# Spreading a 1 x 1024 norm weight over 128 partitions: TensorE with one row, or with all 128 rows of which 127 are zero

## The chip, the core and the metric

The kernel runs on one core of a Trainium2 chip. The metric is the device time of one execution in microseconds, given as the median of several runs. Before the change it is 1381.42 us (three runs, 1381.4 to 1382.62).

## What is computed

Two transformer blocks run one after the other on 256 rows of width 1024: first a block with three mixers, a cross attention and a squared-ReLU feed-forward, then two layers of attention between gated feed-forwards. Only the first lines matter here: the input rows are normalised, scaled by a weight row `g`, and multiplied by `w_in`.

```
def rms_norm(x, g):
    xf = x.astype(jnp.float32)
    y = xf * lax.rsqrt(jnp.mean(xf * xf, axis=-1, keepdims=True) + EPS)
    return (y * g.astype(jnp.float32)).astype(x.dtype)
...
        h = rms_norm(x, pre_mix_g[l])
        z = h @ w_in[l]
```

## The kernel before, in words

The 256 rows are held as two tiles `t` of 128 partitions, and a row's 1024 columns as two halves `b` of 512. The weight matrices stream from HBM in chunks of 1 MB through seven raw buffers, all issued by SP in one order; ACT rounds each chunk to a high part, DVE subtracts to get a low part, and TensorE (PE) forms every product from three partial products. Each engine runs one fixed program; semaphores alone order the engines among each other. A plan of words per stage (`PLAN`) sets the order of the bulk of the work and is not touched.

The change lies in the start-up, before the first word of the plan:

- SP issues the two row tiles of `x` (L564), then the first chunks of `w_in` (L485), then what comes next (L497 and on).
- ACT issues two small transfers of its own: the 4 KB row of the first norm's weight into one partition of `t1` (L934), and the 128 x 128 identity (64 KB) into `tab` (L935). Then it waits for constants (L936), loads an activation table (L937), and squares half of each `x` tile as it lands (L708).
- POOL fills a row of 128 ones in `vv` (L588) and three small constants (L589 to L591). Later it turns sums of squares into inverse roots (L609, L610).
- DVE fills the tile `busy` with ones (L1083), does its half of the squares (L1087), and forms the normalised rows `t1 = x * rstd * gain` half by half (L1022, four instructions), where `gain` for this first norm is read from two PSUM banks.
- PE runs filler products on `busy` (`keep_busy`, L1777), then spreads the weight row over 128 partitions: two matmuls whose stationary operand is the row of ones and whose moving operand is half of the weight row, one row each (L1784). After the identity has landed it runs filler again, transposes the normalised rows four 128 x 128 squares at a time (`turn`, L1402), runs filler a third time, and begins the first product (L1592, L1597, L1600).

ACT copies each turned half out of PSUM (L714) and, between the two halves of tile 0 and those of tile 1, rounds the first half of the first weight chunk (L690); the first product waits for all four copies. `t1` is used as scratch afterwards, so the weight row's place there is overwritten by the normalised rows.

An fp32 matmul or filler stands as two MATMUL instructions in the trace, a transpose as one.

Of the kernel before, what the change touches and what calls it, by code (L numbers as in the profile page):

```python
# [14 lines left out]
P = 128  # L15
# [236 lines left out]
def build(nc, w, table, out):  # L252
    with ExitStack() as ctx:
        def sb(name, shape, dt=F32):
            return ctx.enter_context(nc.sbuf_tensor(name, shape, dt))

        def sem(name):
            return ctx.enter_context(nc.semaphore(name))
# [8 lines left out]
        t1 = sb("t1", [P, TT, D])  # L267
# [6 lines left out]
        vv = sb("vv", [P, TT, D])  # L274
# [55 lines left out]

        end_sum, end_root = sb("end_sum", [P, TT]), sb("end_root", [P, TT])

        first_gain, ones = t1[0:1, 0, :], vv[0:1, 0, 0:P]
        busy = prob[:, 0, 0:P]
        mem_rows = big[:, CH:2 * CH].rearrange("p (t d) -> p t d", t=TT)

        ps = ctx.enter_context(nc.psum_tensor("ps", [P, 8, 512], F32))
# [7 lines left out]
        first_gain_in, ident_in, ones_set, gain_rows, first_hi, first_lo = (  # L345
            sem(n) for n in ("first_gain_in", "ident_in", "ones_set", "gain_rows", "first_hi", "first_lo"))
# [12 lines left out]
            sem(n) for n in ("column_low_sums_out", "column_sums_done", "column_gates_scaled", "late_scale_set"))  # L359
        scale_spread, scale_turned, scale_out = (sem(n) for n in ("scale_spread", "scale_turned", "scale_row_out"))  # L360
        end_sum_set, end_root_set = sem("end_sum_set"), sem("end_root_set")
        busy_set, first_sq = sem("busy_work_set"), sem("first_squares_by_vector")
        s_ready, m_ready, e_ready, p_ready, t_ready, pt_ready, o_ready, o_hi, o_lo = (
            sem(n) for n in ("scores_ready", "max_ready", "exp_ready", "prob_ready", "probT_turned", "probT_ready",
# [10 lines left out]
        def linker(eng, link_sem):  # L375

            count = [0]

            def link(ins):
                count[0] += 1  # L380
                ins.then_inc(link_sem, 1)
                eng.wait_ge(link_sem, count[0])
            return link
# [68 lines left out]
        def norm_at(word):  # L452
# [10 lines left out]
        pre_gains = [w["pre_mix_g"][0], w["mem_g"][0], w["pre_x_g"][0], w["pre_ffn_g"][0]] + [  # L463
            w["norm_g_2"][layer, j] for layer in range(2) for j in (0, 2, 4)]
# [120 lines left out]
        @block.gpsimd  # L585
        def _(pool):
            link = linker(pool, pool_link)
            pool.memset(ones, 1.0).then_inc(ones_set, 1)  # L588
            pool.memset(minus_half[:, :], -0.5).then_inc(const_set, 1)  # L589
            pool.memset(eps_col[:, :], EPS).then_inc(const_set, 1)  # L590
            pool.memset(conv_in[:, :, 0:30], 0.0).then_inc(const_set, 1)  # L591
# [77 lines left out]
        def _(act):  # L669
# [261 lines left out]
                                 up_bank(kind, b, t)[:, 0:P * len(tiles)].rearrange("p (k s) -> p k s", k=len(tiles))  # L931
                                 ).then_inc(hid_hi, 1)

            act.dma_start(first_gain, pre_gains[0]).then_inc(first_gain_in, 16)  # L934
            act.dma_start(tab[:, 0:P], table[:, 0:P]).then_inc(ident_in, 16)  # L935
            act.wait_ge(const_set, 2)  # L936
            act.activation(lam[:, 6:7], eps_col[:, 0:1], ACT.Square)  # L937
            squares(0, x, lambda t, b: act.wait_ge(x_in[t], 16))
# [28 lines left out]
        def _(dve):  # L967
# [57 lines left out]
            def turned_lo(n, t, dst, halves=(0, 1)):  # L1025
                for b in halves:
                    dve.wait_ge(h_hi, 4 * n + 2 * t + b + 1)
                    part = (slice(None), slice(4 * b, 4 * b + 4), slice(t * P, (t + 1) * P))
                    dve.tensor_tensor(dst[1][part], turn_bank(n, t, b).rearrange("p (k s) -> p k s", k=4),
                                      dst[0][part], ALU.subtract).then_inc(h_lo, 1)  # L1030
# [35 lines left out]
            def norm_word(word):  # L1066
# [13 lines left out]
                if word.name in TURN_HALVES:  # L1080
                    turned_lo(n, t, hT, TURN_HALVES[word.name])

            dve.memset(busy, 1.0).then_inc(busy_set, 1)  # L1083
            for t in range(TT):
                dve.wait_ge(x_in[t], 16)
# [173 lines left out]
            def rope(word):  # L1259


                _, count = group_at("diff", word.name[1], word.digit)
                for t in range(TT) if word.half is None else (word.half,):
                    part = rows[:, t, :].rearrange("p (h d) -> p h d", d=64)
                    swapped = rope_t[:, t * P:t * P + P].rearrange("p (h d) -> p h d", d=16)
                    cos_t, sin_t = (m[:, t, :].rearrange("p (h d) -> p h d", h=1) for m in (cos, sin))
                    dve.wait_ge(rows_out[t], count)
                    if count > QK0["diff"] + 1:
                        dve.wait_ge(rope_done[t], count - QK0["diff"] - 1)
                    dve.tensor_tensor(swapped[:, :, 0:8], part[:, :, 8:16], sin_t[:, :, 0:8].broadcast_to([P, 8, 8]),  # L1270
                                      ALU.mult)
                    ins = dve.tensor_tensor(swapped[:, :, 8:16], part[:, :, 0:8],
                                            sin_t[:, :, 8:16].broadcast_to([P, 8, 8]), ALU.mult)
                    link(ins)
                    link(dve.tensor_tensor(part[:, :, 0:16], part[:, :, 0:16], cos_t.broadcast_to([P, 8, 16]), ALU.mult))
                    dve.tensor_tensor(part[:, :, 0:16], part[:, :, 0:16], swapped, ALU.add).then_inc(rope_done[t], 1)
# [89 lines left out]
        def _(pe):  # L1366
# [406 lines left out]
            def keep_busy(n):  # L1773


                for i in range(n):
                    pe.matmul(ps[:, 3, 0:P], busy, busy, start=True, stop=True)  # L1777

            pe.wait_ge(busy_set, 1)
            keep_busy(3)  # L1780
            pe.wait_ge(ones_set, 1)
            pe.wait_ge(first_gain_in, 16)
            for b in range(2):
                pe.matmul(ps[:, b, :], ones, first_gain[:, 512 * b:512 * b + 512], start=True, stop=True).then_inc(gain_rows, 1)  # L1784
            pe.wait_ge(ident_in, 16)
            keep_busy(2)
            for t in range(TT):
                turn(0, t)
            keep_busy(2)
            for kind in STAGES:  # L1790
                for word in WORDS[kind]:
                    if word.c is not None:
                        chunk_ready(word.c)
                    if word.name in TURN_HALVES:
                        t, _, n = norm_at(word)
                        turn(n, t, TURN_HALVES[word.name])
                    elif kind in FFN and word.name == "T":
                        hidden_turn(kind, word)
                    elif kind in FFN and word.name == "R":
                        spread_scales(kind)  # L1800
                    elif kind in ATT and word.name in ("S", "P", "W", "Z"):
                        unit_word(kind, word.name, word.digit)
                    elif word.name in ("tq", "tk"):
                        turn_group(kind, word)
                    elif word.c is None:
                        if kind == "moba":
                            other_step(word.name)
                    elif word.name == "o":
                        out_product(kind, word)
                    elif kind == "moba":  # L1810
                        projection(word)
                    elif word.name in IN_ROWS and kind in GROUPS:
                        group_product(kind, word)
                    elif word.name[0] == "d":
                        down(kind, word)
                    else:
                        up(kind, word)
# [24 lines left out]
```

## Time and profile before

| what | value |
|---|---|
| median of three runs | 1381.42 us (1381.4 to 1382.62) |
| the profiled execution, its own time | 1381.19 us |
| its span, first to last instruction | 1379.5 us |
| PE busy | 1370.9 us, 99% of the span |
| DVE, ACT, POOL busy | 891.9, 741.1, 150.8 us |
| DMA | 255.38 MB, mean 185 GB/s |

The profile is one execution. The time of the run is 1.7 us more than its span, and that part is outside what the trace shows. PE's share of busy time says that PE sets the length of the kernel over nearly all of the span; what happens before its first product and after its last is read from the chain of waits and the timeline at the two ends.

### The profile page before, as it was taken

How to read it: one execution, taken by the hardware profiler on the slowest of the kernel's cores; microseconds unless marked ns; L12 is line 12 of the kernel's file. 1: busy time of each engine (PE TensorE's matmuls, PEld its weight loads, DVE VectorE, ACT ScalarE, POOL GpSimd, SP SyncE). 2: the span in 40 equal slices, each digit the busy share in tenths (PEclk: the TensorE clock that was granted, in tenths of full speed). 3: DMA queues.
4: the chain of work that ended last, by engine and by line, in shares of the span. 5: the costliest groups of instructions: out<-in, count | busy, mean ns of one | idle time of the engine just before them, and what ended most of it. 6: DMA issues, size and time to landing. Idle time of an engine off the chain costs nothing.

```text
span 1379.5 us, 18153 instructions
## 1 busy us (share of the span) xinstructions
PE 1370.9 (99%) x7275; PEld 1159.5 (84%) x7275; DVE 891.9 (65%) x1043; ACT 741.1 (54%) x981; POOL 150.8 (11%) x251
## 2 busy tenths in 40 slices
PE   9999999999999999999999999999999999999998
PEld 8988888888888888878788888888888877888886
DVE  6986657666567666565876665666666656676663
ACT  6647556444455444565764444554444667554443
POOL 1000102111011111110211110111170100100000
PEclk9999999999999999999999999999999999999999
DMA  9954445766548556554357665586655644365550
GB/s 305 318 168 153 133 143 185 223 199 208 186 149 255 190 199 201 173 187 144 128 173 222 204 195 190 168 238 193 200 195 165 206 140 138 120 231 185 196 169 31
DMA packets 121362, 255.38 MB, mean 185 GB/s; under 512 B 6393, under 2 KB 32829, under 8 KB 121278
## 3 DMA queue, kind: packets, MB, share of 16 engines
q1 hardware_dynamic: 117036, 250.99, 55.9%
q0 software_dynamic: 4096, 3.15, 0.9%
q8 instruction: 58, 0.95, 0.3%
q14 instruction: 26, 0.21, 0.1%
q10 hardware_dynamic: 146, 0.07, 0.0%
HBM read 253.14 MB, written 1.05 MB: 184 GB/s over the span
## 4 chain that ended last, share of the span: by engine, by line
PE 98%; ACT 1%; issue 0%; DVE 0%; DVEq 0%; ACTq 0%
PE ps L1679 20%; PE ps L1389 18%; PE ps L1391 18%; PE ps L1390 18%; PE ps L1682 11%; PE ps L1377 1%; PE ps L1379 1%; PE ps L1378 1%; PE ps L1402 1%; PE ps L1412 1%; PE ps L1449 1%; PE ps L1494 1%; PE ps L1656 1%; PE ps L1422 1%; PE ps L1466 1%; PE ps L1717 1%
## 5 line engine op out<-in xcount | busy, mean ns | idle before, releaser
L978 DVE TENSOR_TENSOR w_lo<-raw,w_hi 128x2048 fp32r<-128x2048 f32 x224 | 514.7, 2301 | 275.1 <-ACT w_hi L683 273.8
L683 ACT CAST w_hi<-raw 128x2048 fp32r<-128x2048 f32 x225 | 428.2, 1909 | 211.5 <-PE ps L1391 136.5
L1679 PE MATMUL ps<-hT,w_hi 128*128 128x512 f32 x1216 | 304.4, 392 | 0.1
L1679 PEld LDWEIGHTS ps<-hT,w_hi 128*128 128x128 f32 x1216 | 220.0, 189 | 40.4 <-issue 0.3
L1389 PE MATMUL ps<-w_hi,yT_hi 128*128 128x512 f32 x640 | 252.9, 395 | 0.0
L1391 PE MATMUL ps<-w_hi,yT_lo 128*128 128x512 f32 x640 | 249.5, 390 | 0.0
L1390 PE MATMUL ps<-w_lo,yT_hi 128*128 128x512 f32 x640 | 249.5, 390 | 0.0
L1389 PE MATMUL ps<-w_hi,hT 128*128 128x512 f32 (+1 forms) x496 | 193.8, 391 | 0.0
L1391 PE MATMUL ps<-w_hi,hT 128*128 128x512 f32 (+1 forms) x496 | 188.7, 380 | 0.0
L1390 PE MATMUL ps<-w_lo,hT 128*128 128x512 f32 (+1 forms) x496 | 188.2, 379 | 0.0
L1682 PEld LDWEIGHTS ps<-hT,w_lo 128*128 128x128 f32 x1216 | 165.9, 190 | 11.9
L1682 PE MATMUL ps<-hT,w_lo 128*128 128x256 f32 x1216 | 169.6, 282 | 0.0
L1391 PEld LDWEIGHTS ps<-w_hi,yT_lo 128*128 128x128 f32 x640 | 120.2, 188 | 25.6
L1389 PEld LDWEIGHTS ps<-w_hi,yT_hi 128*128 128x128 f32 x640 | 120.3, 188 | 24.7 <-issue 1.3
L1390 PEld LDWEIGHTS ps<-w_lo,yT_hi 128*128 128x128 f32 x640 | 120.4, 188 | 23.2
L597 POOL DMA_DIRECT2D big<-na_rpb x128 | 66.1, 518 | 444.3 <-PE ps L1682 261.8
L1389 PEld LDWEIGHTS ps<-w_hi,hT 128*128 128x128 f32 x496 | 93.4, 188 | 18.6 <-issue 1.2
L1391 PEld LDWEIGHTS ps<-w_hi,hT 128*128 128x128 f32 x496 | 93.3, 188 | 18.2
L1390 PEld LDWEIGHTS ps<-w_lo,hT 128*128 128x128 f32 x496 | 93.6, 189 | 16.0 <-issue 0.2
L609 POOL TENSOR_SCALAR rstd<-ssq 128x1 f32<-128x1 f32 x36 | 23.9, 665 | 473.7 <-ACT probT L699 456.1
L924 ACT CAST yT_hi<-prob 128x512 fp32r<-128x512 f32 x44 | 27.3, 621 | 84.6 <-DVE prob L1328 62.1
L915 ACT ACTIVATE att_bias<-att_bias 128x512 f32<-128x512 f32 x32 | 20.2, 632 | 61.5 <-DVE att_bias L1321 61.5
(203 smaller groups left out, 1262.0 us busy)
## 6 DMA issues: line engine op xcount, KB each, us to landing
raw<-ffn_wd SPq DMA_DIRECT2D x44, 1024.0 KB, 5.2
raw<-ffn_wg SPq DMA_DIRECT2D x40, 1024.0 KB, 5.6
raw<-ffn_wu SPq DMA_DIRECT2D x40, 1024.0 KB, 5.6
raw<-w_ff SPq DMA_DIRECT2D x32, 1024.0 KB, 5.9
raw<-diff_w_in SPq DMA_DIRECT2D x12, 1024.0 KB, 5.2
raw<-na_w_in SPq DMA_DIRECT2D x12, 1024.0 KB, 5.2
raw<-w_in SPq DMA_DIRECT2D x10, 1024.0 KB, 6.9
raw<-w_xkv SPq DMA_DIRECT2D x8, 1024.0 KB, 11.6
```

The source lines that it names most:

```text
L597: pool.dma_start(bias[p:p + 1], bass.AP(rpb.tensor, (5 - r) * 31 + 15 - c, [[465, 16], [31, 6], [1, 64]])).then_inc(bias_in, 16)
L609: link(pool.tensor_scalar(rstd[:, k:k + 1], ssq[:, k, 0:1], ssq[:, k, 1:2], EPS, ALU.add, ALU.add))
L683: act.copy(hi_part(c), raw[:, c % NRAW, :]).then_inc(hi_done, 1)
L915: act.activation(gate[:, t, :], gate[:, t, :], ACT.Silu).then_inc(gate_done, 1)
L924: act.copy(yT[0][:, column_tiles(b, t), :], hraw[:, t, :].rearrange("p (a s) -> p a s", a=2)).then_inc(hid_hi, 1)
L978: dve.tensor_tensor(lo_part(c), raw[:, c % NRAW, :], hi_part(c), ALU.subtract).then_inc(lo_done, 1)
L1377: pe.matmul(o, hi, src[0][:, k, :], start=(k == 0), stop=False)
L1389: pe.matmul(o, hi, wh[:, i, cols], start=first and i == 0, stop=False)
L1390: pe.matmul(o, hi, wl[:, i, cols], start=False, stop=False)
L1391: ins = pe.matmul(o, lo, wh[:, i, cols], start=False, stop=last and i == len(tiles) - 1)
L1679: pe.matmul(ps[:, 4 + j, :], wh[:, i, j * P:j * P + P], h_both[:, 4 * last + i, :, :], start=first and i == 0, stop=False)
L1682: ins = pe.matmul(ps[:, 4 + j, 0:256], wl[:, i, j * P:j * P + P], hT[0][:, 4 * last + i, :], start=False, stop=last and i == 3)
```

## The change

The row of ones becomes a 128 x 128 tile with ones in its first row and zeros below, and the weight row becomes the first row of a 128 x 1024 tile that is cleared first. The two matmuls that spread it then run over 128 rows. The clearing is put ahead of DVE's other work, the transfer of the weight row waits for it, and so the identity's transfer is issued ahead of the weight row's. One filler product is moved from behind the spreading to ahead of it.

```diff
-        first_gain, ones = t1[0:1, 0, :], vv[0:1, 0, 0:P]
+        first_gain, first_row = t1[:, 0, :], vv[:, 0, 0:P]
...
         def _(pool):
             link = linker(pool, pool_link)
-            pool.memset(ones, 1.0).then_inc(ones_set, 1)
+            pool.memset(first_row, 0.0).then_inc(rows_cleared, 1)
+            pool.wait_ge(rows_cleared, 1)
+            pool.memset(first_row[0:1, :], 1.0).then_inc(ones_set, 1)
...
-            act.dma_start(first_gain, pre_gains[0]).then_inc(first_gain_in, 16)
             act.dma_start(tab[:, 0:P], table[:, 0:P]).then_inc(ident_in, 16)
+            act.wait_ge(gain_cleared, 1)
+            act.dma_start(first_gain[0:1, :], pre_gains[0]).then_inc(first_gain_in, 16)
             act.wait_ge(const_set, 2)
...
+            dve.memset(first_gain, 0.0).then_inc(gain_cleared, 1)
             dve.memset(busy, 1.0).then_inc(busy_set, 1)
...
             pe.wait_ge(busy_set, 1)
-            keep_busy(3)
+            keep_busy(4)
             pe.wait_ge(ones_set, 1)
             pe.wait_ge(first_gain_in, 16)
             for b in range(2):
-                pe.matmul(ps[:, b, :], ones, first_gain[:, 512 * b:512 * b + 512], start=True, stop=True).then_inc(gain_rows, 1)
+                pe.matmul(ps[:, b, :], first_row, first_gain[:, 512 * b:512 * b + 512], start=True, stop=True).then_inc(gain_rows, 1)
             pe.wait_ge(ident_in, 16)
-            keep_busy(2)
+            keep_busy(1)
             for t in range(TT):
                 turn(0, t)
```

Two semaphores (`rows_cleared`, `gain_cleared`) are added.

## Rows read from the trace of the kernel before

**Rows 1.** The page: the chain that ended last, share of the span by engine.

```profile
PE 98%; ACT 1%; issue 0%; DVE 0%; DVEq 0%; ACTq 0%
```

**Rows 2.** What PE waited for, whole span: us in total, times, longest.

```profile
PE ps L1777 <- DVE prob L1083: 1.1, 1, 1.1
PE ps L1592 <- ACT hT L714: 0.6, 1, 0.6
```

**Rows 3.** The chain of waits, first 14 us: start us, us, what.

```profile
1.12 1.65 PE ps L1777 x6
2.76 3.71 PE ps L1784 x4
6.47 1.15 PE ps L1777 x4
7.62 1.75 PE ps L1402 x8
...
9.39 0.58 ACT hT L714
9.97 0.94 ACT w_hi L690
10.92 0.98 ACT hT L714 x2
...
11.95 1.21 PE ps L1592 x8
```

**Rows 4.** Busy time by stretch: from:to, length, five engines, granted clock, DMA share, GB/s.

```profile
3.00:7.00 4.00, 4.00 (x7) 1.45 (x7) 1.73 (x5) 1.70 (x6) 0.95 (x3) 1.00 1.04 383
```

**Rows 5.** PE's groups by form, 3 to 10 us, then 10.65 to 11.4 us.

```profile
L1777 PEld LDWEIGHTS ps<-prob 128*128 128x128 f32 x4 | 0.9, 322 | 1.5 <-DMA tab<-shape_tables 1.5
...
L1777 PE MATMUL ps<-prob 128*128 128x128 f32 x4 | 0.6, 275 | 0.0
L1777 PEld LDWEIGHTS ps<-prob 128*128 128x128 f32 x4 | 0.5, 192 | 0.0
```

**Rows 6.** PE's timeline, a 128-row fp32 matmul of 512 columns (L1546).

```profile
89.26 1.02 PE L1546 MATMUL ps<-big,tab 128*128 128x512 f32 x2
```

**Rows 7.** Single lines, ns min/median/max, first and last start: memsets, a subtraction, the table load.

```profile
L1083 DVE MEMSET prob<- x1: 165/165/165, 0.9 to 0.9; 128x128 f32 x1
...
L588 POOL MEMSET vv<- x1: 194/194/194, 0.8 to 0.8; 1x128 f32 x1
...
L994 DVE TENSOR_TENSOR w_lo<-raw,w_hi x2: 1217/1218/1218, 12.6 to 13.8; 128x1024 fp32r<-128x1024 f32 x2
...
L937 ACT ACT_TABLE_LOAD  x1: 1283/1283/1283, 1.8 to 1.8; - x1
```

**Rows 8.** Transfers by line, issue and landing: L934, L935, L564, first L485, L597.

```profile
L934 ACTq DMA_DIRECT2D t<-pre_mix_g x1: 528/528/528, 0.8 to 0.8; - x1
...
L935 ACTq DMA_DIRECT2D tab<-shape_tables x1: 364/364/364, 1.4 to 1.4; - x1
...
DMA to landing us min/median/max: 4.8/4.8/4.8
...
L564 SPq DMA_DIRECT2D x_rows<-x x2: 390/404/418, 0.8 to 1.2; - x2
...
DMA to landing us min/median/max: 3.7/4.2/4.7
...
L485 SPq DMA_DIRECT2D raw<-w_in x1: 427/427/427, 1.7 to 1.7; - x1
DMA to landing us min/median/max: 7.3/7.3/7.3
...
L597 POOL DMA_DIRECT2D big<-na_rpb x128: 512/513/756, 231.6 to 986.4; - x128
...
DMA to landing us min/median/max: 4.4/5.7/9.0
```

**Rows 9.** DVE's timeline, 3 to 14 us: start us, us, what, idle before.

```profile
6.59 2.73 DVE L1022 SCALAR_TENSOR_TENSOR t<-x_rows,rstd,ps 128x512 f32<-128x512 f32 x4
```

More of the change, by code:

```diff
@@ L361, in build @@
         end_sum_set, end_root_set = sem("end_sum_set"), sem("end_root_set")
+        rows_cleared, gain_cleared = sem("selector_rows_cleared"), sem("first_gain_cleared")
         busy_set, first_sq = sem("busy_work_set"), sem("first_squares_by_vector")
```

## The prediction

> **What bounds the kernel now.** I read the chain that ended last first: 98% of the span is PE [rows 1]. Then what PE waited for: after its first filler it stands still for only one wait of note, the 0.6 us before its first product (L1592) for ACT's copies [rows 2]. So from 11.95 us on PE runs through, and whatever moves the start of that product moves the end by as much; nothing later gives it back. The question is what sets 11.95 us, and the chain over the first 14 us answers it [rows 3]: filler to 2.77, the two one-row matmuls (four MATMULs) from 2.76 to 6.47, filler to 7.62, the eight transposes of tile 0 to 9.37, then ACT alone (copy, rounding, two copies) to 11.95. Every step up to 9.37 is PE's, and it is a slow PE.
>
> **The clock.** The granted clock reads 1.00 between 3 and 7 us [rows 4], yet the durations disagree with that column: a weight load of the filler takes 322 ns about 6.4 us and 192 ns at 10.7 us, and four filler MATMULs take 1.15 us in the chain there, 0.61 us here [rows 3, 5]. I read this as the lower level (1.2 GHz) until some point close to 10.6, in the last transposes, and 2.4 GHz from there. It rose behind an unbroken stretch of filler and transposes over 128 rows; the filler of 1.12 to 2.77 and the one-row matmuls behind it had not brought it. Whether one-row matmuls are too little for the clock no row can settle, but the change gives it 128 rows throughout.
>
> **The change, part by part.**
>
> *POOL's two memsets.* One of 194 ns becomes two of about that [rows 7], and POOL's constants come 0.2 to 0.4 us later. PE needs the ones only after its filler, at 4.5 us below; ACT needs the constants only behind its second transfer. Hidden: 0.
>
> *DVE's clearing of 128 x 1024.* No row shows it. Below, the 128-column memset, 0.17 us; above, a subtraction of the same 1024 columns, 1.22 us [rows 7]. I take 1.2, the row of the same size. `busy` is then filled at 0.90 + 1.2 + 0.17 = 2.3 instead of 1.07. DVE's own next work waits for `x`, whose first tile lands at 0.8 + 3.7 = 4.5 [rows 8], so DVE loses nothing.
>
> *Filler, 3 to 4.* Eight MATMULs at 1.65 / 6 = 0.275 us [rows 3]: 2.2 us, from 2.3 to 4.5. On the path only if the weight row is there by then.
>
> *ACT's queue.* The identity is issued 0.53 us earlier, in the weight row's place; it isn't needed until after the spreading, so it gains nothing. ACT then stands until the clearing is done, 2.1, and issues the weight row (0.53 us), to 2.6. Behind it wait the table load (1.28 us) and a short activation, done at about 4.1 instead of 3.3; ACT's next work waits for `x` at 4.5. Hidden, with 0.4 us to spare. SP's order is unchanged.
>
> *The weight row's landing,* the term that decides. Before, it was issued at 0.8 into idle DMA engines and was there by 2.76 [rows 3, 8]: under 1.95 us. Now it is issued at 2.1, and from 3 us on the DMA engines are full (share 1.04) [rows 4]. Lower bound: the old latency, landing by 4.0. Upper bound: behind SP's first `w_in` chunk, issued at 1.7 and landing at 9.0 [rows 8]; the 24 KB transfers of POOL, issued beside weight chunks later on, take 4.4 to 9.0 us too [rows 8]. The nearest row is the identity on the same queue: issued at 1.4, it took 4.8 and landed at 6.2, just behind the second `x` tile (1.2 + 4.7 = 5.9), which had been issued ahead of it. Small as it was, it waited its turn. The weight row now stands behind both, and I take the same 6.2. PE began its filler 0.23 us after the identity's landing (weight load at 6.4), so spreading starts at **6.4** instead of 2.76.
>
> The Trainium skill speaks against so late a landing: "DMA: Bandwidth & Descriptors", section "Queues, rings and completion order", says that each DMA engine takes the queues in turn, a packet at a time, so that a short transfer waits for one packet and not for the queue ahead. By that the weight row would be there at about 4.5. The identity's row here does not look like it; the rule is kept as the first rival.
>
> *The two matmuls.* Four MATMULs of 512 columns, 3.71 us at the lower clock [rows 3]. 128 rows instead of one change nothing: the 128-row filler's 0.275 us for a quarter of the columns is if anything dearer by the column. 6.4 + 3.71 = 10.1. DVE's first half needs only the first pair (8.3); its second starts at 10.1 and takes 2.73 / 4 = 0.68 [rows 9], done at 10.8.
>
> *Filler, 2 to 1,* on the path: two MATMULs, 0.58 instead of 1.15 us. To 10.7.
>
> *The transposes.* I leave the clock's rise at 10.6, since filler and spreading over 128 rows now fill the stretch behind which it stood. At 2.4 GHz four transposes cost as much as four fillers, 0.45 us by spacing (0.61 with the last one's tail), not 1.75 / 2. The first half of tile 0 is out at 11.15, the second at 11.6 instead of 9.37. ACT now copies the first half at 11.2, and from there works through: one more copy (0.49) ahead of the 0.58 + 0.94 + 0.98 + 0.06 = 2.56 us that stood between 9.39 and 11.95 [rows 3]. 11.2 + 0.49 + 2.56 = 14.25. Tile 1's halves (DVE to 12.2) are turned before ACT wants them at 13.3.
>
> **Sum:** 14.25 - 11.95 = **+2.3 us**. On the profiled execution (1381.19, of which 1379.5 is span) that makes 1383.5; the median stands 0.2 above it, so 1383.7 us. A measurement of this kernel can tell some 0.2% from no change, 2.76 us: my forecast is a loss too small to be told.
>
> **Rivals.**
>
> *1. The weight row lands at once (not slower).* With landing by 4.3, spreading starts as the filler ends, at 4.5, and 128 rows have run unbroken from 2.3. If the clock then rises two passes in, at 6.4, the other two cost 0.43 each (two such MATMULs at 2.4 GHz take 1.02 with a 0.59 tail [rows 6]), spreading ends at 7.2, the second half of tile 0 is turned at 8.5, and ACT reaches its rounding at 9.1. There the first weight chunk (9.0) is the next thing late. Product at 11.35: **-0.6 us, 1380.8**; with the clock down to the end, 4.5 instead of 6.4 in the sum of rival 3, +1.2. For it: the old landing and the skill's rule. Against: the identity's 4.8 us.
>
> *2. The weight row queues behind the first weight chunk (slower).* Issue at 2.1 is behind that chunk's 1.7, as the identity was behind `x`. Landing 9.0, start 9.2, 2.8 later than in the sum: **+5.1, 1386.5**; +5.9 with the lower clock. It becomes a loss that can be told from a start of about 6.9 on. For it: POOL's small transfers, up to 9.0 us. Against: ACT's queue is not SP's.
>
> *3. The change doesn't do what it says.* Zeros beneath one live row count no more than one row, or the idle gap from 4.5 to 6.4 costs the clock its rise; it stays at 1.2 GHz through the turns of tile 0. 10.1 + 0.58 + 1.75 = 12.45, and 2.58 from there as from 9.37: 15.0, **+3.1, 1384.5**.
>
> **How the numbers follow.** Forecast 0.42 (start 5.8 to 6.9: +1.6 to +3.0, 1383.0 to 1384.4); rival 1 0.24 (-0.6 to +1.2); rival 2 0.24 (+3.2 to +5.9); rival 3 0.10. Slower by over 2.76: a fifth of the forecast's band, most of rival 2 and of rival 3, 0.08 + 0.23 + 0.08 = 0.39. Faster by as much has no case: the first chunk's landing stops rival 1 at -0.6; 0.03 for what I have not seen. The rest, 0.58, is no change. The range leaves out the end of rival 2: 1380.8 to 1386.6.
>
> **What would show it.** The weight row's issue on ACT near 2.1; DVE's memset near 1.2 us; L1784 starting at 6.4 after an idle of 1.9 us put down to the transfer; its four MATMULs still near 0.93 apart; filler loads at 192 ns and transposes at 0.11 spacing from tile 0 on; L1592 at 14.25. L1784 at 4.5 makes rival 1, at 9 rival 2; turns 0.22 apart make rival 3. I am wrong altogether if L1592's start moves and the end does not move with it.

## The result and the profile after

The median after is 1383.87 us (22 runs, 1383.25 to 1384.65) against 1381.43 us before in the same measurement (22 runs, 1381.12 to 1383.65): a ratio of 1.0016, 95% interval 1.001 to 1.0022. The change is a loss of 2.4 us, the size that was forecast. It is below the 2.76 us that the prediction took as tellable, but with 22 runs each the interval stays above 1. The profiled execution took 1383.62 us, of which 1381.8 us is span, 2.3 us more than before.

The chain of waits over the first 15 us of after (start us, us, what), which answers to [rows 3]:

```profile
1.08 0.92 DVE t L1087
...
2.03 4.27 DMA t<-pre_mix_g
...
6.43 3.72 PE ps L1789 x4
...
10.18 0.76 DVE t L1026
...
10.99 0.67 PE ps L1407 x4
...
11.68 0.59 ACT hT L717
12.27 0.94 ACT w_hi L693
13.21 0.98 ACT hT L717 x2
...
14.24 0.86 PE ps L1597 x5
```

Before, every step up to 9.37 us was PE's. Now the chain begins with DVE's clearing, goes over the weight row's transfer, and PE comes in only at 6.43 us. The first product starts at 14.24 instead of 11.95 us. From its start to the end of the span it is 1381.8 - 14.24 = 1367.56 us here and 1379.5 - 11.95 = 1367.55 us before: with spans that are rounded to 0.1 us, the whole difference between these two profiles arises ahead of the first product, and nothing later gives any of it back.

What PE waited for over the whole span (us in total, times, longest), the lines up to its first product, which answers to [rows 2]:

```profile
PE ps L1782 <- DVE prob L1088: 2.2, 1, 2.2
PE ps L1789 <- DMA t<-pre_mix_g: 2.2, 1, 2.2
PE ps L1597 <- ACT hT L717: 0.8, 1, 0.8
...
PE ps L1407 <- DVE t L1026: 0.2, 1, 0.2
```

The second line is new: PE is through with its filler at about 4.3 us and stands 2.2 us until the weight row is there.

The timeline of after, all engines (start us, us, engine, line, operation, and in brackets the idle time before it):

```profile
1.08 0.91 DVE L1087 MEMSET t<- 128x1024 f32 x1 [1.08 <-PEq L1833]
...
2.19 2.07 PE L1782 MATMUL ps<-prob 128*128 128x128 f32 x8 [2.19 <-DVE prob L1088]
...
9.13 0.34 PEld L1782 LDWEIGHTS ps<-prob 128*128 128x128 f32 x1 [0.52 <-issue]
...
9.98 0.19 PEld L1782 LDWEIGHTS ps<-prob 128*128 128x128 f32 x1 [0.52 <-issue]
10.20 0.60 PE L1407 MATMUL ps<-tab,t 128*128 128x128 f32 x4
10.84 0.58 ACT L717 CAST hT<-ps 128x512 fp32r<-128x512 f32 x1 [4.06 <-PE ps L1407]
```

Two weight loads of the filler tell the clock, as in [rows 5]: 340 ns at 9.13 us is the lower level (1.2 GHz), 190 ns at 9.98 us the upper one (2.4 GHz). Before, the rise stood close to 10.6 us, in the last transposes; now it stands in the last spreading matmul or just behind it, and all sixteen transposes run at the upper level.

Busy time by stretch of after, with the columns of [rows 4]:

```profile
3.00:7.00 4.00, 1.83 (x7) 1.47 (x7) 1.40 (x4) 2.48 (x6) 1.24 (x2) 1.00 1.04 389
```

PE is busy for 1.83 of these 4 us; before it was busy for all of them. The DMA engines are as full as before (share 1.04), and the weight row now has to land in this stretch.

**Where the 2.3 us come from.** Three pieces make them up. The spreading starts 6.43 - 2.76 = 3.67 us later and takes as long as before. From its end to the first product it is 14.24 - 10.15 = 4.09 us instead of 11.95 - 6.47 = 5.48, so 1.39 us are won. The experiments split this gain between the shorter filler and the clock.

### The profile page after: what moved, and what is told of

Same layout as the page of the kernel before. It is cut to its first block, busy times and chain, and to the rows that moved or that the text cites. A ratio compares the mean times of both kernels' runs of the same rounds, so it can differ in the third digit from the quotient of the medians.

```text
span 1381.8 us, 18155 instructions
## 1 busy us (share of the span) xinstructions
PE 1369.6 (99%) x7275; PEld 1158.5 (84%) x7275; DVE 892.9 (65%) x1044; ACT 740.9 (54%) x981; POOL 152.8 (11%) x252
## 3 DMA queue, kind: packets, MB, share of 16 engines
HBM read 253.14 MB, written 1.05 MB: 184 GB/s over the span
## 4 chain that ended last, share of the span: by engine, by line
PE 98%; ACT 1%; issue 0%; DMA 0%; DVE 0%; DVEq 0%; ACTq 0%
PE ps L1684 20%; PE ps L1394 18%; PE ps L1396 18%; PE ps L1395 18%; PE ps L1687 10%; PE ps L1382 1%; PE ps L1384 1%; PE ps L1383 1%; PE ps L1417 1%; PE ps L1454 1%; PE ps L1407 1%; PE ps L1499 1%; PE ps L1661 1%; PE ps L1427 1%; PE ps L1722 1%; PE ps L1481 1%
```

## The experiments

In this table the row's times are its issue on ACT and its landing; "rest" is the time from the product's start to the end of the span. All times are us of the profiled execution. The spreading of e3, e8 and e9 is read from the timeline, where that of before starts at 2.69.

| kernel | row issued, landed | spreading | product | span | rest |
|---|---|---|---|---|---|
| before | 0.81, by 2.7 | 2.76 to 6.47 | 11.95 | 1379.5 | 1367.55 |
| after | 2.03, 6.30 | 6.43 to 10.15 | 14.24 | 1381.8 | 1367.56 |
| e1_one_row | 2.02, 6.65 | 6.79 to 10.54 | 15.56 | 1383.1 | 1367.54 |
| e5_gap_filled | 2.03, 6.66 | 6.79 to 10.54 | 14.63 | 1382.1 | 1367.47 |
| e2_swapped | 1.24, 4.90 | 5.04 to 8.79 | 14.24 | 1381.8 | 1367.56 |
| e6_chunks_held | 2.03, 5.95 | 6.08 to 9.83 | 14.36 | 1382.2 | 1367.84 |
| e7_issued_late | 2.77, 7.83 | 7.97 to 11.72 | 16.09 | 1383.6 | 1367.5 |
| e3_filler | as before | 3.12 to 6.88 | 12.35 | 1381.9 | 1369.55 |
| e4_no_wait | 0.80, 4.4 | 4.58 to 8.33 | 12.50 | 1380.8 | 1368.3 |
| e8_row_96 | 0.80, by 2.5 | 2.55 to 5.90 | 11.26 | 1379.5 | 1368.24 |
| e9_before_again | as before | 2.70 to 6.48 | 11.93 | 1381.2 | 1369.27 |
| e10_after_again | 2.03, 6.38 | 6.51 to 10.27 | 14.68 | 1382.1 | 1367.42 |

### What the 128 rows are worth

**After, with matmuls over one row** (everything else of the change stays):

```diff
-                pe.matmul(ps[:, b, :], first_row, first_gain[:, 512 * b:512 * b + 512], start=True, stop=True).then_inc(gain_rows, 1)
+                pe.matmul(ps[:, b, :], first_row[0:1, :], first_gain[0:1, 512 * b:512 * b + 512], start=True, stop=True).then_inc(gain_rows, 1)
```

> The changed kernel, but its two spreading matmuls run over one row again; the clearing, the wait for it, the order of the two transfers and the filler stay as changed. Theory A (the loss is the weight row's late landing; the 128 rows bring the clock's rise forward and so give a part back): spreading starts at 6.4 us and lasts 3.7 as now, but the clock is still low in the filler and the turns of tile 0, so the first product starts at about 15.0 instead of 14.24 and the time is about 1384.7 us. Theory C (the 128 rows bring nothing, the clock rises near 10 us anyway): first product at 14.2, 1383.9 us.

The median was 1384.75 us (1384.52 to 1385.0) beside 1383.18 us of before, ratio 1.0012 (1.0003 to 1.0021). The chain of waits of this kernel, in parts:

```profile
2.02 4.63 DMA t<-pre_mix_g
...
6.79 3.75 PE ps L1789 x4
10.54 0.72 PE ps L1782 x2
11.26 1.72 PE ps L1407 x8
...
15.56 1.22 PE ps L1597 x8
```

Eight transposes take 1.72 us, the lower level of [rows 3]: with one row the clock rises only about 13.0 us, behind them. From the end of spreading to the product it is 15.56 - 10.54 = 5.02 us. Before had two filler products there and 5.48 us, so the shorter filler is worth about 0.46 us here. The medians cannot show so small a step: this kernel was measured beside a before of 1383.18 us, after itself beside one of 1381.43.

**After, with the idle gap filled:** seven filler products ahead of the spreading instead of four, to learn whether the 2.2 us of standing still holds the rise back.

```diff
-            keep_busy(4)
+            keep_busy(7)
```

> The changed kernel with 7 filler products instead of 4 ahead of the spreading, so that PE's 2.2 us of standing still before the row's landing are filled. Theory A with a clock that wants an unbroken stream: filler ends near 5.9, spreading starts at 6.4 as now, but the clock rises before it ends (weight loads at 192 ns from about 8 us), spreading ends about 0.9 earlier, first product at 13.2 to 13.5, time 1382.9 to 1383.2 us. Rival: the gap cost nothing, the clock still rises near 10: first product at 14.2, 1383.9 us.

The median was 1383.78 us (1382.02 to 1384.07) beside 1381.95, ratio 1.0009 (1.0 to 1.0018). In the chain of waits of this kernel:

```profile
2.03 4.63 DMA t<-pre_mix_g
...
6.79 3.75 PE ps L1789 x4
10.54 0.43 PE ps L1782 x2
10.97 0.50 PE ps L1407 x4
...
14.63 1.22 PE ps L1597 x8
```

The filler loads still take 340 ns at 9.48 and 10.34 us, so the rise came no earlier than in after, and the 0.39 us by which the product is later are, but for 0.03, the row's landing, 6.66 instead of 6.30. The gap cost the clock nothing. This profile and that of e1 have the same landing and the same end of spreading (10.54); they differ in the rows and in the filler ahead of the spreading (seven products against four): 15.56 against 14.63, 0.93 us. After has the four filler products of e1, and there too it is 4.09 us from the end of spreading to the product, against 5.02 with one row: **0.93 us for 128 rows instead of one**. That the spreading should be work over many rows is thus the part of the change that holds. The worth depends on when the rise falls: from the end of spreading to the product it is 4.09 us in after and here, 4.41 in e10, 4.53 in e6 and 4.37 in e7, against 5.02 in the one profile with one row, so 0.5 to 0.9 us.

### When the weight row lands

**Before, with the two transfers of ACT swapped:** no clearing, no wait, one row, the identity first.

```diff
-            act.dma_start(first_gain, pre_gains[0]).then_inc(first_gain_in, 16)
             act.dma_start(tab[:, 0:P], table[:, 0:P]).then_inc(ident_in, 16)
+            act.dma_start(first_gain, pre_gains[0]).then_inc(first_gain_in, 16)
```

> The kernel before, with nothing changed but the order of ACT's two transfers: identity first, weight row second, no clearing and no wait. The row is issued at 1.2 us, beside the second tile of x, instead of 0.8. Theory A (a small transfer issued once x is under way waits behind x, whenever it is issued): it lands at 5.5 to 6.2, spreading starts at 5.7 to 6.4, all at the low clock, first product at 14.9 to 15.6, time 1384.4 to 1385.1 us: the order alone costs more than the whole change. Theory B (what costs is the wait for the clearing, which puts the issue at 2.0): the row lands some 2 to 2.5 us after its issue, at 3.2 to 3.7, spreading starts at 3.4 to 3.9, time 1382.0 to 1382.6 us.

The median was 1383.65 us (1383.57 to 1383.88) beside 1383.18, ratio 1.0005 (0.9996 to 1.0013). The chain of waits of this kernel, in parts:

```profile
1.24 3.67 DMA t<-pre_mix_g
...
5.04 3.75 PE ps L1784 x4
8.79 1.15 PE ps L1777 x4
9.94 1.72 PE ps L1402 x8
...
14.24 1.22 PE ps L1592 x8
```

The landing, 4.90 us, fell between the values that were put ahead. Issued 0.44 us later than before, the row lands at least 2.2 us later: on its own the swap of the two issues costs 2.3 us at the product. That the product then starts at 14.24 us, exactly as in after, is a coincidence of two sums. The row is 1.39 us earlier at the spreading, but with one row, two fillers and slow transposes it is 14.24 - 8.79 = 5.45 us from there, as before (5.48).

**After, with SP's first weight chunk held until the row has landed.** A single run.

```diff
             if c == 0:
+                sp.wait_ge(first_gain_in, 16)
```

> The changed kernel, but SP holds the first weight chunk back until the weight row has landed, so that only x and the identity are ahead of the row or beside it. Theory A (the row waits behind x): it lands at 5.7 to 6.2, spreading starts at 5.9 to 6.4. Rival (it is the weight chunks' traffic that delays it): it lands by 5 and spreading starts by 5.2.

It took 1383.96 us. The row landed at 5.95 us, which is also when the second tile of `x` lands. With the weight chunks out of the way, the 4 KB row still needs 3.92 us. In four profiles with the same issue and the chunks not held it landed at 6.30, 6.38, 6.65 and 6.66 us, so the chunks account for some 0.35 to 0.7 us (one profile against four). That the load that is left, `x` above all, makes most of the rest is likely but not shown: no run holds `x` back. Holding the chunks wins nothing in this profile. From the end of spreading to the product it took 4.53 us, since most of tile 0's transposes ran at the lower level (1.52 us for eight), and the rest is 0.3 us longer.

**After, with the row issued later still,** behind ACT's table load and first activation. A single run.

```diff
-            act.wait_ge(gain_cleared, 1)
-            act.dma_start(first_gain[0:1, :], pre_gains[0]).then_inc(first_gain_in, 16)
             act.wait_ge(const_set, 2)
             link(act.activation(lam[:, 6:7], eps_col[:, 0:1], ACT.Square))
+            act.wait_ge(gain_cleared, 1)
+            act.dma_start(first_gain[0:1, :], pre_gains[0]).then_inc(first_gain_in, 16)
```

> The changed kernel, but the weight row is issued behind ACT's table load and first activation, at about 3.9 us instead of 2.0. Theory A (a small transfer waits behind what was committed ahead of it): landing moves by 2 us or more, to 8.3 or later, spreading starts at 8.5 or later. Rival (the engines take the queues in turn, and 6.3 was set by something else): landing at 6 to 6.5, spreading at 6.4 as now.

It took 1385.31 us. In the chain of waits:

```profile
2.77 5.06 DMA t<-pre_mix_g
...
16.09 1.21 PE ps L1597 x8
```

The issue came at 2.77 us, earlier than expected: the table load no longer stands behind the wait for the clearing and starts at 1.25 us. The row landed at 7.83 us, ahead of the value expected, between the second `x` tile and the first weight chunk (about 9.1). Over the four issue times, 0.80, 1.24, 2.03 and 2.77 us, the landing goes from at most 2.5 over 4.90 and 6.30 to 6.66 to 7.83 us: from 1.24 us on, each 0.1 us of delay costs about 0.2 us of landing (2.93 us over 1.53). Why the DMA engines serve the row so stays open.

### Other ways to get 128 rows

**Before, with the filler moved alone:**

```diff
-            keep_busy(3)
+            keep_busy(4)
...
-            keep_busy(2)
+            keep_busy(1)
```

> The kernel before, with only the filler moved (4 products ahead of the spreading and 1 behind it, for 3 and 2). Theory A: 0.55 us more ahead, 0.58 less behind, both on the path: spreading from 3.3 to 7.0, first product at 11.95 within 0.1, time 1381.4 within 0.3 us. A rival in which the filler's place decides when the clock rises: first product 0.5 us or more away from 11.95.

The median was 1383.37 us (1381.27 to 1384.41), ratio 1.0002 (0.9993 to 1.0011). Spreading started 0.43 us later (3.12 for 2.69 in the timelines), as the longer filler says, and the shorter filler behind it won nothing back: PE then waited for the normalised rows (L1022), and its transposes began at 7.78 us. In this profile `x` was the later one (DVE began L1022 at 6.98 us, at 6.59 in before), and the product is later by as much, 12.35 for 11.95 us, where 11.95 within 0.1 was expected. With the row at the head of the queue it is thus `x` that sets when the transposes can begin, and filler ahead of them is free up to there.

**After, without the wait for the clearing:** the row goes into 32 partitions with one transfer of 128 KB at the head of ACT's queue, and only partitions 32 to 127 are cleared, by POOL and DVE; PE alone waits for that. The selector's rows 1 to 31 are zero, so these copies count for nothing.

```diff
+            pool.memset(first_gain[32:64, :], 0.0).then_inc(gain_cleared, 1)
...
+            act.dma_start(first_gain[0:32, :], bass.AP(pre_gains[0].tensor, pre_gains[0].offset, [[0, 32], [1, D]])).then_inc(first_gain_in, 16)
             act.dma_start(tab[:, 0:P], table[:, 0:P]).then_inc(ident_in, 16)
-            act.wait_ge(gain_cleared, 1)
-            act.dma_start(first_gain[0:1, :], pre_gains[0]).then_inc(first_gain_in, 16)
...
-            dve.memset(first_gain, 0.0).then_inc(gain_cleared, 1)
             dve.memset(busy, 1.0).then_inc(busy_set, 1)
+            dve.memset(first_gain[64:128, :], 0.0).then_inc(gain_cleared, 1)
...
-            keep_busy(4)
+            keep_busy(3)
...
+            pe.wait_ge(gain_cleared, 2)
```

> 128 rows without the wait: the transfer writes the weight row into partitions 0 to 31 (128 KB for 4) at the head of ACT's queue, and only partitions 32 to 127 are cleared, by DVE and POOL, so that nothing has to wait; the stationary tile's zeros take the copies out. Filler as in the kernel before. Theory A: the row lands at 2.5 to 3.3, spreading starts by 3.4, the unbroken stream of 128 rows brings the clock's rise ahead of the turns, and the first product starts at 11.3 to 12.0 (x lands up to 0.3 later behind the 128 KB): 1380.8 to 1381.5 us. Theory D (128 rows cost by themselves, in the matmuls or in the memsets): above 1382 us.

The median was 1382.58 us (1381.84 to 1383.69), ratio 0.9997 (0.9988 to 1.0006). The transfer at 0.80 us landed only at about 4.4 us, past the 2.5 to 3.3 that were expected: 32 rows and 128 KB lost what the place at the head of the queue had won. So place is not all. In after the identity (64 KB) is issued from the same place, at 0.80 us, and takes 4.1 us, where the 4 KB row took under 2. The product came at 12.50 us, 1.74 us earlier than in after and 0.55 later than before.

**The row in partition 96, at the head of the queue.** One row of 4 KB, issued first as before; DVE clears partitions 0 to 95 behind `busy`; the ones stand in row 96; the matmuls run over 97 rows. The clearing and the transfer touch different partitions, so neither waits for the other.

```diff
-            pool.memset(first_row[0:1, :], 1.0).then_inc(ones_set, 1)
+            pool.memset(first_row[96:97, :], 1.0).then_inc(ones_set, 1)
...
+            act.dma_start(first_gain[96:97, :], pre_gains[0]).then_inc(first_gain_in, 16)
             act.dma_start(tab[:, 0:P], table[:, 0:P]).then_inc(ident_in, 16)
-            act.wait_ge(gain_cleared, 1)
-            act.dma_start(first_gain[0:1, :], pre_gains[0]).then_inc(first_gain_in, 16)
...
-            dve.memset(first_gain, 0.0).then_inc(gain_cleared, 1)
             dve.memset(busy, 1.0).then_inc(busy_set, 1)
+            dve.memset(first_gain[0:96, :], 0.0).then_inc(gain_cleared, 1)
...
-            keep_busy(4)
+            keep_busy(3)
...
+            pe.wait_ge(gain_cleared, 1)
...
-                pe.matmul(ps[:, b, :], first_row, first_gain[:, 512 * b:512 * b + 512], start=True, stop=True).then_inc(gain_rows, 1)
+                pe.matmul(ps[:, b, :], first_row[0:97, :], first_gain[0:97, 512 * b:512 * b + 512], start=True, stop=True).then_inc(gain_rows, 1)
```

> 97 rows without any wait: the weight row goes into partition 96, at the head of ACT's queue as in the kernel before and with its 4 KB; only partitions 0 to 95 are cleared, by DVE behind the filler's tile; the ones stand in row 96. Filler as in the kernel before. Theory A (all of the loss was the late landing; running over all these rows brings the clock's rise forward): the row is there by 2.8, spreading starts by 3.0 and lasts at most 3.7, the clock is high before the turns of tile 0 are over, the first product starts at 11.1 to 11.7 instead of 11.95. The time is lower than the kernel before's by 0.3 to 0.8 us where nothing later waits; a theory E, from the profiles of the filler and the no-wait runs: from the first product to the end it takes 1367.5 us in an execution in which the fifth weight chunk (the first w_xkv chunk) lands in time, and 1 to 2.5 us more where it lands late, so that an earlier start is partly or wholly lost there. Rival: the rows cost by themselves, first product at 11.95 or later.

The timeline of this kernel:

```profile
2.55 3.35 PE L1790 MATMUL ps<-t,vv 97*128 97x512 f32 x4
...
4.26 0.34 PEld L1790 LDWEIGHTS ps<-t,vv 97*128 97x128 f32 x1 [0.52 <-issue]
...
6.15 0.30 PEld L1782 LDWEIGHTS ps<-prob 128*128 128x128 f32 x2 [1.55 <-DMA tab<-shape_tables]
...
7.35 0.42 PEld L1407 LDWEIGHTS ps<-tab,t 128*128 128x128 f32 x4 [0.90 <-DVE t L1026]
...
11.26 1.22 PE L1597 MATMUL ps<-hT,w_hi 128*128 128x256 f32 x8 [0.82 <-ACT hT L718]
```

With 97 rows from 2.55 us on the clock is up by 6.15 us, and all transposes are fast. They begin at 7.35 us, when DVE has the rows; that is `x` again. The first product starts at 11.26 us, 0.69 us **earlier** than in before. Yet the span is the same 1379.5 us, and the median, 1381.73 us (1381.21 to 1384.14) beside 1382.59, gives a ratio of 0.9994 (0.9985 to 1.0003): not to be told from no change. Here, for the first time, the start of the first product moved and the end did not move with it. Where the 0.69 us went follows in the next section.

### Where an earlier start goes

**Before and after once more, unchanged,** in the same measurement as the kernel above.

> The kernel before, unchanged, for a profile on this chip. Theory E: first product at 11.9 to 12.4; from there to the end of the span 1367.5 us if the fifth weight chunk lands within 8 us of its issue, 1 to 2.5 us more if it takes 9 or more. Rival: from the first product to the end it is always 1367.5 us and the spread of this kernel's times comes from the start.

> The changed kernel, unchanged, beside the kernel before on this chip. Theory E: first product at 14.2 to 14.7 and 1367.5 us from there to the end, with a spread of the times below 1 us, since PE comes to the fifth chunk 2.3 us later and finds it landed; against a kernel before that waits for it in some executions the ratio is 1.0005 to 1.0016. Rival: the ratio is 1.0016 on every chip.

Before came to 1383.13 us (1381.72 to 1384.37, ratio 1.0002, 0.9993 to 1.0012), after to 1383.64 us (1383.45 to 1384.25, ratio 1.0007, 0.9998 to 1.0016). This profile of before has its product at 11.93 us, and 1369.27 us from there instead of 1367.55. The chain of waits of this repeat of before between 24 and 50 us, without PE's pieces:

```profile
26.56 11.12 DMA raw<-w_xkv
37.71 1.91 ACT w_hi L683
39.71 2.29 DVE w_lo L978
...
42.32 0.20 ACT lam L825
42.55 1.28 ACT L844
...
44.63 0.20 ACT big L845
```

The second chunk of `w_xkv`, the sixth weight chunk in SP's order, landed at 37.7 us; in the first profile of before it was there at 35.2 us. (What was expected here and for e8 named the fifth chunk.) ACT waits for it with its rounding (L683), and what is queued behind on ACT, a table load and the gelu (L844, L845), comes too late for PE. What PE waited for in the repeat, from 2 to 60 us:

```profile
PE ps L1377 <- ACT big L845: 1.5, 1, 1.5
```

What ACT waited for between 24 and 50 us, in the first profile of before and then in the repeat:

```profile
ACT w_hi L683 <- DMA raw<-w_xkv: 1.1, 1, 1.1
```

```profile
ACT w_hi L683 <- DMA raw<-w_xkv: 3.5, 2, 2.7
```

PE goes on at 44.97 us, 7.26 us after that landing. In the first profile of before PE starts the same matmul 43.14 - 11.95 = 31.19 us after its first product, without a wait. So the sixth chunk may land up to some 31.19 - 7.26 = 23.9 us after the first product. Landing at 35.2 us it is covered by a product at 11.95, landing at 37.7 only by one at 13.8 or later. In the two profiles of after (landings 35.2 and 36.9) it is covered. In e3 it landed at 38.1, 25.8 us after the product, and PE waited 1.4 us for the gelu.

The sixth chunk is not what e8 lost its start to. The chain of waits of e8 between 8 and 26 us, in parts:

```profile
8.99 9.87 DMA big<-mem
...
18.88 2.56 ACT big L712 x8
...
21.46 1.28 ACT L842
...
22.75 0.61 ACT big L842
...
23.50 0.35 PE ps L1382
```

The rows of `mem`, the memory that the cross attention reads, land at 18.86 us. ACT squares them, and a table load and an activation (L842) stand behind that on ACT; PE waits 0.40 us for this activation. In before ACT starts its squares at the same time (18.89 us), but PE comes later to the same matmul, and finds the activation done. The timeline of before:

```profile
23.61 0.28 PE L1377 MATMUL ps<-hT,w_hi 128*128 128x256 f32 x1
```

From the first product to this matmul it is 23.50 - 11.26 = 12.24 us in e8 and 23.61 - 11.95 = 11.66 in before: 0.58 of the 0.69 us are lost here, 12 us behind the first product. At the sixth chunk, which landed 24.4 us after the product, PE of e8 does not wait. From the two starts, 23.50 and 23.61, one may estimate that in before this activation is covered by only 0.1 us. e4 loses most of its 0.8 us at a third place: the fifth chunk landed at 34.1 us there, and PE waits 0.3 us for its low part (L983) at 38.39. So at least three transfers behind the start-up are only just covered, and an earlier first product meets that of `mem` first.

Where PE waits for none of the three (before, after, e1, e2, e5, e7, e10), the rest is 1367.4 to 1367.6 us. A late sixth chunk fits the spreads, 1381.1 to 1384.6 us for before in all its runs and 1383.25 to 1384.65 for after, and it makes the loss look smaller where before itself came out longer (1.0007 beside 1382.59) than in the first measurement (1.0016 beside 1381.43). Only the profiled executions show a chunk's landing; that it explains every longer execution is not shown, nor why it varies.

**Taking the late chunk off ACT's way.** In the plan of the first block one rounding step (`s`) is moved behind the gelu's words, with the row in partition 96 and with before:

```diff
-    "moba": ("g0 s a0 glu u0 mem s consts s lambda taps0 w0 s s K0 gate_norm taps1 s taps2 K1 s gate_scale taps3 K2 s "
+    "moba": ("g0 s a0 glu u0 mem s consts lambda taps0 w0 s s s K0 gate_norm taps1 s taps2 K1 s gate_scale taps3 K2 s "
```

> The 97-row kernel with one more edit, in the plan of the first stage: the rounding of the sixth weight chunk (the second w_xkv chunk) is moved behind the two steps that stood behind it on ACT and DVE. Theory E, as the profile of the kernel before on this chip mends it (it is the sixth chunk, not the fifth: ACT waits for its landing with the activation for PE's next product queued behind): first product at 11.2 to 11.6 as in the 97-row run, from there to the end 1367.3 to 1367.7 us whenever the chunk lands, all runs within 1 us of each other, median 1380.6 to 1381.2 us, faster than the kernel before by 0.05 to 0.15%. Rival: the moved rounding makes the product that needs the sixth chunk wait, above 1382 us.

> The kernel before with that plan edit alone. Theory E: first product at 11.9 to 12.4, from there to the end 1367.3 to 1367.7 us, the upper group of this kernel's times (1383 to 1384.5) disappears, median 1381.2 to 1381.9 us. Rival: the upper group stays, so the late chunk was not its cause.

Both lost, where faster executions were expected. The first came to 1384.96 us (1383.54 to 1385.69, ratio 1.0019, 1.001 to 1.0027), the second to 1384.2 us (1383.4 to 1386.12, ratio 1.0018, 1.0009 to 1.0027). What PE waited for from 8 us to 70 us, with the row in partition 96 and then with before:

```profile
PE ps L1382 <- DVE w_lo L982: 2.3, 2, 1.8
```

```profile
PE ps L1377 <- DVE w_lo L978: 2.7, 2, 1.8
```

The gelu is in time now, but the chunk is rounded so late that PE waits for its low part instead (the longer of the two waits, 1.8 us in both). With the row in partition 96 the wait for the activation behind `mem` stays as in e8, 0.4 us. Behind the waits for the low part the clock falls too: the granted clock over 40 to 50 us is 0.83 in both, where before has 1.00. No version was found that beats before by more than can be told.

## Why the prediction was right

**The bound.** It rested on one reading: that whatever moves the first product moves the end by as much. From before to after this holds within the rounding of the spans (1367.55 and 1367.56). It is not general, though. For starts earlier than before's it fails, as e8 shows. For later ones it fails where before itself waits for the sixth chunk: from the repeat of before to the repeat of after the product moved by 14.68 - 11.93 = 2.75 us and the end by 1382.1 - 1381.2 = 0.9 us, so that something later did give a part back.

**DVE's clearing** took 0.91 us, inside the bounds 0.17 to 1.22 and under the 1.2 taken. It didn't matter which: it began 0.18 us later than put down, so `busy` was filled at 2.14 instead of 2.3, and the row's issue came at 2.03 instead of 2.1. **The filler** took 2.07 us instead of 2.2. **POOL and ACT's table load** stayed hidden, as costed: the load and the activation were done at 4.04 us, and `x` came at 4.7.

**The weight row's landing** was the term that decided. It was put at 6.2 and measured at 6.30 us, spreading from 6.43 for 6.4. The choice of the identity's row [rows 8] as the nearest one was right in kind: a small transfer on ACT's queue lands late when it is issued behind SP's loads. In number it was lucky, since other profiles of the same issue have 6.38 to 6.66. By the rule of the Trainium skill ("DMA: Bandwidth & Descriptors", section "Queues, rings and completion order"), that each DMA engine takes the queues in turn, a packet at a time, the prediction estimated about 4.5 us. No run with this issue time showed that, with the weight chunks (6.30) or without (5.95). Nor did the row wait for all that was issued ahead of it, since it landed well before the first weight chunk (about 9 us), so rival 2 fell as well.

**The two matmuls** took 3.71 us over 128 rows as over one. Right in all; single MATMULs start 0.86 us apart, the 0.93 of the prediction has the last one's tail in it.

**Filler, clock and transposes** came out at the right sum by two errors that cancel. The rise was left at 10.6 and came by 9.98, so the first transposes began at 10.20 instead of 10.7 and ACT's first copy at 10.84 instead of 11.2. Then the second half of tile 0 set the pace: DVE formed it from 10.18 to 10.94, its transposes were done at 11.66 (11.6 predicted), and ACT copied it at 11.68, where the sum has it too. The prediction had DVE's time right and did not see that it was the step that decides. With it decisive, a rise that is earlier still wins something only if it falls into the spreading and shortens that, as in e8, where the four MATMULs took 3.35 us.

**The rivals.** Rival 1 (the row lands at once) needs an issue at the head of the queue, as in e8, which the change gives up. Rival 3 said that zeros beneath one live row might count no more than one row, or that the gap might cost the rise; e1 beside after, and e5, refute both halves, with 0.93 us for the rows and nothing for the gap.

**The number.** 14.25 us for the product's start was 14.24, +2.3 us was +2.3 in the span and +2.4 in the medians. The medians agree partly by luck: 19 of the 22 executions of before in that measurement were under 1382 us. In the later one before came to 1382.59 and the unchanged after to 1383.64, 1.05 us apart and not to be told from no change. Two sums beside the forecast do not close. Rival 1, with ACT's rounding at 9.1, gives 9.1 + 0.94 + 0.98 + 0.06 = 11.08 by its own terms, not 11.35. Starts of 5.8 to 6.9 give +1.7 to +2.8 us, not +1.6 to +3.0. Neither bears on the forecast.

## What to carry to other kernels

A small transfer's price depends on its place among the others: the same 4 KB row took under 2 us at the head and 3.7 to 5.1 us when it was issued 0.4 to 2 us later, so an ordering wait ahead of it is paid in landing time. Size counts beside the place, as the 128 KB of e4 show. When a buffer must be cleared around a row that is loaded, put the two into different partitions and let only the reader wait for both. And before pricing a gain in the start-up at its full length, look for the next transfer that is only just covered: of 0.69 us won at the first product, 0.58 were gone 12 us later.

## What the runs showed of the hardware that was not expected

- Matmuls over one row did not bring the clock's rise. In e1 and e2 3.75 us of them, between filler products, leave every load ahead of the transposes at the lower level. Over 97 or 128 rows, all but one of them zeros, the upper level was there in every profile before tile 0's transposes were over: in these runs rows of zeros count.
- The granted clock of the stretch from 3 to 7 us reads 1.00 before and after, while filler loads there take 322 ns before and 333 ns after, the lower level. The loads, not that column, tell the level in the first microseconds.
- DVE cleared 128 x 1024 words in 0.91 us, where a subtraction over as many columns takes 1.22 [rows 7].
- The landing of one and the same 1 MB chunk in an unchanged program differed by 2.5 us between two profiles (35.2 and 37.7 us), more than the whole effect under study.
